# The RWKV-7 scan's X products, and its state's parts of Z and y, issued in halves of 32 stationary columns

### What does this kernel compute?

```python
def _wkv7_step(S, inp):
    r, w, k, v, kk, a = inp
    sa = jnp.einsum('bhvk,bhk->bhv', S, kk)
    S = S * w[:, :, None, :] - sa[..., None] * (kk * a)[:, :, None, :] + v[..., None] * k[:, :, None, :]
    y = jnp.einsum('bhvk,bhk->bhv', S, r)
    return S, y
...
    _, y_fwd = lax.scan(_wkv7_step, S0, (r_t, tm(decay[0]), tm(kd[0]), v_t, kk_t, tm(a[0])))
    _, y_bwd = lax.scan(_wkv7_step, S0, (r_t, tm(decay[1]), tm(kd[1]), v_t, kk_t, tm(a[1])), reverse=True)
```

### What does the change do?

Three groups of products are issued as two instructions each, for stationary columns 0 to 31 and 32 to 63, which write partitions 64p to 64p+31 and 64p+32 to 64p+63: the X products of every level, the state's part of Z and the state's part of y. The moving side is the same for both halves. In Z, the products with the state stood in an order in which the first eight did not wait for the end of the products ahead of them; now all of them wait, and the order is that of the other loops.

```diff
-        SAME = [(i, p) for i, p in HEADS if i // 4 != p]
-        OTHER = [(i, p) for i, p in HEADS if i // 4 == p]
...
+        def quarter(p, q):
+            return slice(64 * p + 32 * q, 64 * p + 32 * q + 32)
...
                         for i, p in HEADS:
-                            last = e.matmul(spread(PS[own(p), b:b + 2, :], lv)[:, i], d.T[own(p, cn), i, :], side(d.X[own(p, cn), i, :], lv, d.x_side), start=True, stop=True)
+                            for q in range(2):
+                                last = e.matmul(spread(PS[quarter(p, q), b:b + 2, :], lv)[:, i], d.T[own(p, cn), i, 32 * q:32 * q + 32],
+                                                side(d.X[own(p, cn), i, :], lv, d.x_side), start=True, stop=True)
                         last.then_inc(*pe.on("X", *u, lv))
...
                         w.wait_ge(dv["S", n, ci - 1])
-                        for i, p in SAME + OTHER:
-                            if (i, p) == OTHER[0]:
-                                w.wait_ge(across)
-                            last = e.matmul(PS[own(p, cn), bank(b, i), col(i)], d.AR[own(p), 0, i, cs], d.S[own(p), i, :], start=False, stop=i % 4 == 3)
+                        w.wait_ge(across)
+                        for i, p in HEADS:
+                            for q in range(2):
+                                last = e.matmul(PS[quarter(p, q), bank(b, i), col(i)], d.AR[own(p), 0, i, c0 + 32 * q:c0 + 32 * q + 32], d.S[own(p), i, :], start=False, stop=i % 4 == 3)
...
                         for i, p in STRAIGHT:
-                            last = e.matmul(PS[own(p), bank(by, i), col(i, cn)], d.S[own(p), i, :], d.AR[own(p), 1, i, cs], start=i % 4 == 0, stop=False)
+                            for q in range(2):
+                                last = e.matmul(PS[quarter(p, q), bank(by, i), col(i, cn)], d.S[own(p), i, 32 * q:32 * q + 32], d.AR[own(p), 1, i, cs], start=i % 4 == 0, stop=False)
```

### What does the profiler show before the change?

The page is one execution under the profiler, slowest core; times in us unless marked ns, Lnnn a source line. Parts: engine busy times, 40 slices in busy tenths (PEclk is TensorE's granted clock), DMA queues, the critical chain, the costliest instruction groups (busy, mean ns, idle before and its releaser), DMA issues.

```text
span 2600.0 us, 54588 instructions
## 1 busy us (share of the span) xinstructions
PE 2505.0 (96%) x23472; PEld 2331.7 (90%) x23472; DVE 1998.4 (77%) x3066; ACT 1537.2 (59%) x2510; POOL 51.9 (2%) x57
## 2 busy tenths in 40 slices
PE   8999999989999999999999999999898899999999
PEld 8779998868887899999999999999897799998999
DVE  5555547775544799999999999999877788675884
ACT  4435434464432677777777777777666566564663
POOL 0001100000000000000000000000003000000000
PEclk9999999978999999999999999999999999998999
DMA  6223452300003599999999999999732255541453
GB/s 246 73 74 122 178 190 100 107 1 4 20 4 115 206 376 337 367 340 368 341 366 335 372 337 370 335 373 345 287 139 105 78 192 191 188 173 50 171 181 128
DMA packets 83257, 538.46 MB, mean 207 GB/s; under 512 B 9488, under 2 KB 9616, under 8 KB 38976
## 3 DMA queue, kind: packets, MB, share of 16 engines
q1 hardware_dynamic: 82368, 530.68, 55.2%
q0 software_dynamic: 640, 4.22, 0.4%
HBM read 533.81 MB, written 1.05 MB: 206 GB/s over the span
## 4 chain that ended last, share of the span: by engine, by line
PE 87%; DVE 7%; ACT 4%; issue 1%; DMA 1%; DVEq 0%; SPq 0%; PEldq 0%; ACTq 0%
PE ps L576 23%; PE ps L577 23%; PE ps L578 23%; PE ps L1469 2%; DVE sl L534 2%; PE ps L591 1%; PE ps L582 1%; PE ps L2000 1%; PE ps L1463 1%; PE ps L1447 1%; PE ps L1454 1%; DMA ring<-ws_d 1%; PE ps L2145 1%; PE ps L1425 1%; PE ps L819 1%
## 5 line engine op out<-in xcount | busy, mean ns | idle before, releaser
L2227 DVE TENSOR_TENSOR sl<-ring,sh 128x1024 fp32r<-128x1024 f32 x613 | 718.1, 1219 | 13.5 <-ACT sh L2185 10.6
L2185 ACT ACTIVATE sh<-ring 128x1024 fp32r<-128x1024 f32 x613 | 609.0, 1061 | 1.3 <-DVE xl L2070 1.3
L576 PE MATMUL ps<-sh,xh 128*128 128x256 f32 (+2 forms) x2012 | 568.0, 282 | 2.1 <-DVE sl L534 1.2
L578 PE MATMUL ps<-sh,xl 128*128 128x256 f32 (+2 forms) x2012 | 567.5, 282 | 0.0
L577 PE MATMUL ps<-sl,xh 128*128 128x256 f32 (+2 forms) x2012 | 567.0, 282 | 0.0
L576 PE MATMUL ps<-xh,sh 128*128 128x256 f32 (+2 forms) x1856 | 538.5, 290 | 22.8 <-DVE sl L534 12.7
L577 PE MATMUL ps<-xl,sh 128*128 128x256 f32 (+2 forms) x1856 | 531.2, 286 | 0.0
L578 PE MATMUL ps<-xh,sl 128*128 128x256 f32 (+2 forms) x1856 | 529.0, 285 | 0.0
L534 DVE TENSOR_TENSOR sl<-ring,sh 128x1024 fp32r<-128x1024 f32 (+1 forms) x341 | 401.0, 1201 | 74.6 <-ACT sh L527 74.3
L527 ACT ACTIVATE sh<-ring 128x1024 fp32r<-128x1024 f32 (+1 forms) x341 | 338.8, 1021 | 111.2 <-PE ps L578 102.8
L576 PEld LDWEIGHTS ps<-sh,xh 128*128 128x128 f32 x2012 | 377.8, 188 | 11.8 <-DVE sl L534 1.6
(11 more groups left out here) (555 smaller groups left out, 3861.1 us busy)
## 6 DMA issues: line engine op xcount, KB each, us to landing
ring<-ws_d SPq DMA_DIRECT2D x229, 1024.0 KB, 7.2
ring<-ws_d SPq DMA_DIRECT2D x80, 1536.0 KB, 6.4
ring<-ws_d SPq DMA_DIRECT2D x225, 512.0 KB, 6.5
ring<-ws_d SPq DMA_DIRECT2D x24, 1408.0 KB, 6.0
ring<-ws_d SPq DMA_DIRECT2D x4, 1256.0 KB, 5.4
ring<-ws_d SPq DMA_DIRECT2D x2, 1088.0 KB, 5.0
scan_t<-scn_d POOLq DMA_DIRECT2D x1, 1844.0 KB, 7.5
ring<-ws_d SPq DMA_DIRECT2D x1, 1248.0 KB, 5.6
```

Of the source, the lines that this page charges most:

```text
L576: e.matmul(out, ah, bh, start=start, stop=False)
L578: return e.matmul(out, al, bh, start=False, stop=stop)
L2185: e.activation(out, raw(u)[:, a:z], ACT.Copy).then_inc(*af.on("high", u, i))
L2227: e.tensor_tensor(l, raw(u)[:, a:z], f32(h), SUB).then_inc(s_fd if i < 2 else s_fp, 1)
```

### What were the times without the change?

| | us |
|---|---|
| time, median of 3 runs | 2608.56 |
| lowest and highest of them | 2607.54, 2610.41 |
| span of the profiled execution | 2600.0 |
| PE busy in it | 2505.0 (96%), 23472 matmuls |
| DVE busy in it | 1998.4 (77%) |
| ACT busy in it | 1537.2 (59%) |
| chain that ended last, share of PE | 87% |

### Faster or slower?

Run time went up by 1.8%.

The changed kernel takes 2654.73 us (median of 4, 2652.3 to 2659.3) against 2608.05 us before in the same runs: the ratio is 1.0185, 95% interval 1.0167 to 1.0203. It is slower by 47 us, where 12 us less were forecast.

A forecast was written before the change was run, and what follows sets the result against it. The prediction took PE to set the scan's pace, with X products its largest part: 17 - 1 - 4 = 12 us off 2608.6, so 2597 us, range 2588 to 2608; faster by over 0.2% had 0.72, within 0.2% 0.20.

The forecast's parts named there:

- The hold of a quarter of the array falls with the columns loaded, and the halves start 8 to 9 ns apart: X bursts on PE: narrower loads hold a quarter under 60 ns, so a burst takes 0.54 us instead of 0.93.
- Issue allows that pace: PE in the scan: instructions can start every 8 to 9 ns, since a short chunk's T burst starts one every 7.6.
- 17 us less to execute: X products on PE in the scan: 43 bursts, each 0.39 us shorter, take 17 us off.
- Nothing gained from the state's parts of Z and y, 1 us lost to the earlier wait: Z and y, 7 bursts each: 64 moving columns hold a place longer, no gain; Z's wait costs 7 x 0.15 us.
- 4 us for ACT and DVE between the levels, now less hidden: Scan, between levels: shorter PE bursts leave less to hide ACT and DVE behind, taking 4 us off the gain.
- The strongest way to slower: Halved bursts: same-row halves don't overlap or width changes drain the array, 57 bursts lose 0.15 us each; slower had 0.08.

### Why was the prediction wrong?

**The main cause.** PE's instructions come in blocks of 256 (16 KB, one packet of the instruction queue), and in the scan PE runs many of them faster than they come. With the change PE stood idle for over 0.3 us without a semaphore wait 34 times instead of 8, for 35.9 us instead of 5.0, each time before the same place of a count to 256; all its idle time in the scan rose from 12.2 to 44.0 us. At full granted clock the packets of the changed kernel's scan started 3.74 us apart on average (3.80 when it was run again), and 3.78 to 3.81 us apart in five kernels with quite different work: X halved, Z and y halved, one half of X left out, T issued twice (the T bursts are the products ahead of X at each level), X halved and T in part twice. No two in any scan started closer than 3.25 us. Before, the average was 3.89 us, so the kernel was already within 4% of that pace. The change adds 3584 instructions to the stretch from the first full chunk on, 14 blocks, which at 3.74 to 3.80 us each are 52 to 53 us; the stretch grew by 53.2 us, from 208.4 to 261.6.

That instructions cost this and not the form of the products is shown by two kernels that differ in little else: with one half of each X product issued and the other left out the kernel took 2596.5 us, with both halves 2631.29. The second halves give PE 2 us more to execute by the pace of their bursts and 10.75 more blocks to fetch, and they cost 35 us, some of it by a lower clock (34.1 us at half clock in the scan instead of 6.8). Wide products do it too: the T bursts issued twice, 64 columns wide, added as many instructions, and PE's stops at the 256th instruction rose from 5.0 to 15.5 us at an unchanged clock. That kernel lost 1.17%, 30 us, of which the duplicates' own work is some 19.

The Trainium skill has the unit, in "Runtime: NRT & Kernel Launch", section Instruction fetch mechanics: each engine's instruction memory is refilled in 16 KiB blocks of 256 instructions, and the sequencer drives a DMA queue of its own for it. The trace agrees: 16 more packets of 16 KB for 3648 more instructions, and stops 256 instructions apart. The page calls the cost of crossing a boundary "mostly hidden", since dispatch is slower than the refill; in this scan PE stopped for up to 2.1 us there, 35.9 us in all, and the measurement decides.

**The hold of a quarter of the array falls with the columns loaded, and the halves start 8 to 9 ns apart: right.** They start 9.0 ns apart with four places in use and 16.5 ns with two, which holds a place some 35 ns, where 64 columns hold it 60. By that a burst needs 64 x 0.009 = 0.58 us instead of 0.93, and PE has 43 x 0.35 = 15 us less to execute; 17 were forecast.

**"Issue allows that pace": this is the step that failed.** The prediction took it that instructions would be there every 8 to 9 ns, from the 7.6 ns between the matmuls of one burst of 32. That burst shows what the engine can do with instructions that are there; a block holds 128 matmuls with their loads, and 128 of them in 3.74 us is 29 ns a matmul, the very pace of the old X bursts. The bursts of T at some 17 ns and those of X at 29.5 had balanced out around that pace: in 650 to 750 us the trace before has 27 instruction packets, 3.7 us for each. The forecast added up 17 us less to execute, 1 us for an earlier wait and 4 us for waits on the other engines. It had no term for the 3648 instructions that the change adds, and that term, 52 us by the account above, was the largest. It stood in the profile before: eight stops of PE with "issue" as releaser and no engine to blame.

**Nothing gained from the state's parts of Z and y, 1 us lost to the earlier wait: half right.** Their halves of 64 moving columns take 1.10 us for 64 matmuls, as 32 took before. But with them alone the kernel took 2619.22 instead of 2606.88 us, 0.37% or 10 us by the ratio, and they add 896 instructions, 3.5 blocks. The earlier wait has no price of its own that the runs could tell from nothing: with as many wide duplicates in the place of these halves, and without the wait, the kernel took 2649.49 us where the change took 2648.16, each within plus or minus 7 to 9 us.

**4 us for ACT and DVE between the levels, now less hidden: not seen.** PE's waits for the two came to 5.4 us in the scan before and 5.5 after.

**The strongest way to slower (no overlap of halves with the same rows, or a drain at a change of width, 2617 us): wrong mechanism, right side, too small.** "Slower" had a chance of 0.08 there. The halves overlap. With one half of X left out, so that narrow X bursts alternate with wide ones as in the change but no instruction is added, the kernel was 0.37% faster. "TensorEngine Tiling (Array Packing)" in the Trainium skill, section Tiling Modes, says that a change of mode drains the engine. No loss from it can be seen here, though the gain of that run (10.9 us in the scan, of 17 that PE had less to do) leaves room for a small one beside the blocks; no run isolates it.

**The clock, a second part.** The granted clock was at half (1.2 instead of 2.4 GHz) for 78.5 us of the changed scan and for 17.1 before. Intervals between packets that half clock touched took 4.50 us on average there instead of 3.74, 24 of them, about 18 us; before, 5 such intervals were some 7 us over in all. PE's busy time in the scan rose from 196.2 to 217.6 us although the halves have 15 us less to execute, and the clock is the only cause of that which the traces show. It is a likely reason why the parts add up to less (0.88% and 0.37%) than the whole (1.85%); the change repeated cost 1.58%, with an interval of 1.24 to 1.92 that holds both. That the account by blocks alone comes out within 1 us is partly luck: the kernel before too had some 18 us above 3.74 us a block, from slower blocks and half clock, where the change has 19, most of them from the clock; and the two profiled executions are the fastest before and the slowest after, 57 us apart where the medians are 47.

What makes the clock fall stays open. PE's stops are the natural suspect, but they do not go with it: the halves of Z and y alone and those of X alone both had 34.1 us at half clock, with PE idle for 16.4 and 38.7 us; and both parts together had 78.5 us with PE idle for 44.0.

### What carries over to other kernels?

Where a stretch is made of small matmuls, count PE's instructions beside its work: here 256 instructions, 128 matmuls with their loads, came every 3.74 to 3.81 us on average at full clock in six kernels with different work, and never less than 3.25 us apart. So splitting a product gains nothing once the mean is at 29 ns a matmul. "issue" without a releaser in the middle of a burst, and restarts that lie 128 matmuls apart, are the mark of it; then fewer and larger instructions should help, which no run here tried, and less work for the array in as many instructions helps in part only: with one half of X left out 10.9 of 17 us came off the scan. A pace read from one short burst is no evidence for a pace over several hundred.

### What did the runs show of the hardware?

- Instruction packets of 16 KB each took 0.9 to 1.5 us, and never started closer than 3.25 us in any scan, though DMA moved only 8 to 10 GB/s there. PE went on 2.2 to 2.9 us after the start of the last packet where it had stopped. What fills the rest of those 3.3 us no run shows.
- Of tiles of 64 rows and 32 stationary columns, four in use give a matmul of 32 moving columns every 9.0 ns, two in use one every 16.5 ns; of tiles with 64 stationary columns, two give one every 29.5 ns and four one every 16.8 ns. With 64 moving columns, issuing each product as two of 32 stationary columns took as long as one of 64 (64 matmuls in 1.10 us where 32 took 1.10 us).
- The time at half clock differs between executions of the same kernel: 78.5 and 61.4 us in the scan, which took 261.6 and 255.7 us, with PE idle for 44.0 and 44.7 us of it. A longer idle time did not come with it.
